# Attention in eleven batches of up to 1024 score columns, with several value stretches in one

## The edit

The eight heads of the first token tile become one batch of 1024 columns (two groups of four heads before), for the selected, the window and the DSA branch; the second tile keeps four heads to a batch. Fourteen batches become eleven. The values of several groups run in one stretch: at steps 2, 4, 7 and 10 instead of 1, 3, 4, 6, 8, 9, 11 and between the projections. The DSA values of the second tile get their own columns of the TO banks. Unit 13 is rounded and subtracted ahead of the loop, and one round of the top-k moves ahead of the split of unit 11.

```diff
-BATCHES = _nsa(0) + _nsa(1) + [("dsa", qt, g) for qt in range(2) for g in range(2)]
+BATCHES = [
+    ("sel", 0, 0), ("win", 0, 0), ("cmp", 0, 0),
+    ("sel", 1, 0), ("sel", 1, 1), ("win", 1, 0), ("win", 1, 1), ("cmp", 1, 0),
+    ("dsa", 0, 0), ("dsa", 1, 0), ("dsa", 1, 1)]
-VALUE_GROUPS = [(0, 1), (2, 3), (4,), (5, 6), (7, 8), (9,), (10, 11), (12, 13)]
-VALUES_AT = {1: 0, 3: 1, 4: 2, 6: 3, 8: 4, 9: 5, 11: 6}
+VALUE_GROUPS = [(0,), (1,), (2,), (3, 4), (5, 6), (7,), (8,), (9, 10)]
+VALUES_AT = {2: (0, 1, 2), 4: (3,), 7: (4, 5), 10: (6, 7)}
-SLOT_FREE = {5: 1, 7: 2, 10: 4, 12: 5}
+SLOT = {0: 0, 1: 1, 3: 2, 4: 3, 5: 0, 6: 1, 8: 2, 9: 0, 10: 1}
+SLOT_FREE = {5: 1, 6: 2, 8: 4, 9: 5}
 def heads_of(b):
-    return 8 if BATCHES[b][0] == "cmp" else 4
+    kind, qt, _ = BATCHES[b]
+    return 4 if kind != "cmp" and qt else 8
 # ScalarE, mixer
                     kcT[:, 0:N_CMP], turn_bank("cmpo")[:, 0:N_CMP], ACT.Copy, scale=0.5).then_inc(kc_done, 1)
+                split(l, at, 13)
                 exps(1)
...
-                    split(l, at, 2 * c + 1 + tok)
+                    if k:
+                        split(l, at, 2 * c + 1 + tok)
                     drain_gate(c, tok)
...
-                    if k in (5, 10):
-                        split_o("nsa", k // 10, ychi, 0)
+                    if k in (3, 8):
+                        split_o("nsa", k // 8, ychi, 0)
 # VectorE, mixer
                 dve.tensor_tensor(hid_t, hid_t, hid_v, ALU.mult).then_inc(gelu_inner, 1)
+                topk_round()
                 split(l, at, 11)
...
                 mask_and_max(1)
+                split(l, at, 13)
                 topk_round()
...
-                    weigh(k + 1)
-                    if k in (6, 8):
+                    if k + 1 < NB:
+                        weigh(k + 1)
+                    if k == 6:
                         topk_round()
-                    if k == 8:
+                    if k == 6:
                         selection_bias()
                     if k + LEAD < NB:
                         mask_and_max(k + LEAD)
-                    split(l, at, 2 * c + 1 + tok)
+                    if k:
+                        split(l, at, 2 * c + 1 + tok)
...
-                weigh(13)
...
 # TensorE, mixer
-                    pairs = range(4) if kind == "cmp" else range(2 * g, 2 * g + 2)
+                    pairs = range(4) if heads_of(b) == 8 else range(2 * g, 2 * g + 2)
...
-                    if k in VALUES_AT:
-                        strip_values(VALUES_AT[k])
+                    for n in VALUES_AT.get(k, ()):
+                        strip_values(n)
...
-                strip_values(7)
                 project(1, 0, ychi, yclo, 0)
```

## The program it belongs to

```python
for l in range(DEPTH):
    x = x + 0.5 * swiglu(rms_norm(x, ffn1_norm[l]), ...)
    h = rms_norm(x, mix_norm[l])
    (a_q, ..., merge_gate) = jnp.split(h @ w_in[l], offsets, axis=-1)
    y_a = dsa_mixer(...)    # 8 heads, keys picked by top-k of an index score
    y_b = pool_mixer(...)
    y_c = nsa_mixer(...)    # 8 heads: o = g0*compressed + g1*selected + g2*window
    g_a, g_b, g_c = jnp.split(jax.nn.sigmoid(merge_gate), 3, axis=-1)
    merged = g_a * (y_a @ proj_a[l]) + g_b * (y_b @ proj_b[l]) + g_c * (y_c @ proj_c[l])
    x = x + merged @ w_out[l]
    x = x + 0.5 * swiglu(rms_norm(x, ffn2_norm[l]), ...)
```

## Where the time went without the edit

| what | value |
|---|---|
| median of 3 runs | 1194.32 us (1194.15 to 1194.35) |
| profiled execution, its span | 1194.0 us, 1192.2 us |
| TensorE busy | 1177.6 us, 99% |
| VectorE busy | 979.5 us, 82% |
| ScalarE busy | 618.5 us, 52% |
| TensorE waits for VectorE's gates (L1231) | 1.0 us in 2 waits |
| TensorE waits for VectorE's wlo (L956) | 2.2 us in 2 waits |

### Its profile

One profiled execution on the slowest core, in us unless ns is written; L12 is line 12 of the kernel. 1 busy time (PEld: TensorE's weight loads), 2 busy tenths in 40 slices (PEclk: granted clock), 3 DMA queues, 4 the chain that ended last, 5 costly groups with the idle time before them and its releaser, 6 DMA issues.

```text
span 1192.2 us, 18931 instructions
## 1 busy us (share of the span) xinstructions
PE 1177.6 (99%) x6442; PEld 965.8 (81%) x6442; DVE 979.5 (82%) x2136; ACT 618.5 (52%) x1044; POOL 72.3 (6%) x151
## 2 busy tenths in 40 slices
PE   7999999999999999999999999999999999999997
PEld 6888888887778888888888888888877788888886
DVE  7988887676979698888788898775779796988886
ACT  6544446646664454544464444465666645444443
POOL 5300000420000000000000000024000000000000
PEclk9999999999999999999999999999999999999999
DMA  9655554552545455455565555545444354655554
GB/s 378 227 197 178 187 204 148 201 186 92 177 142 184 170 205 201 175 208 181 206 224 200 207 181 210 190 145 195 151 151 143 142 212 145 229 192 205 206 179 143
DMA packets 37143, 223.53 MB, mean 187 GB/s; under 512 B 6752, under 2 KB 9440, under 8 KB 11232
## 3 DMA queue, kind: packets, MB, share of 16 engines
q1 hardware_dynamic: 35360, 216.36, 50.9%
q10 hardware_dynamic: 1696, 6.43, 1.6%
q0 software_dynamic: 32, 0.00, 0.0%
HBM read 218.58 MB, written 1.05 MB: 184 GB/s over the span
## 4 chain that ended last, share of the span: by engine, by line
PE 89%; DVE 8%; issue 2%; ACT 1%; DMA 0%; DVEq 0%; ACTq 0%
PE G L1407 22%; PE G L1408 21%; PE G L1409 21%; DVE wlo L956 4%; PE TO L1409 3%; PE TO L1407 3%; PE TO L1408 3%; PE SC L1407 3%; PE SC L1409 3%; PE SC L1408 3%; PE SC L1627 2%; PE TO L1674 1%; PE TO L1423 1%; PE TO L1617 1%; DVE gates L1231 1%
## 5 line engine op out<-in xcount | busy, mean ns | idle before, releaser
L956 DVE TENSOR_TENSOR wlo<-raw,whi 128x1024 fp32r<-128x1024 f32 x396 | 469.1, 1226 | 99.3 <-ACT whi L581 97.4
L581 ACT ACTIVATE whi<-raw 128x1024 fp32r<-128x1024 f32 x396 | 397.4, 1053 | 254.8 <-PE G L1409 137.0
L1407 PE MATMUL G<-whi,xhi 128*128 128x512 f32 x1184 | 463.9, 392 | 3.2 <-DVE wlo L956 2.2
L1408 PE MATMUL G<-wlo,xhi 128*128 128x512 f32 x1184 | 457.5, 386 | 0.0
L1409 PE MATMUL G<-whi,xlo 128*128 128x512 f32 x1184 | 457.4, 386 | 0.0
L1407 PEld LDWEIGHTS G<-whi,xhi 128*128 128x128 f32 x1184 | 222.3, 188 | 56.0 <-DVE wlo L956 4.4
L1409 PEld LDWEIGHTS G<-whi,xlo 128*128 128x128 f32 x1184 | 222.4, 188 | 45.6
L1408 PEld LDWEIGHTS G<-wlo,xhi 128*128 128x128 f32 x1184 | 222.5, 188 | 42.7
L1044 DVE STREAM_TRANSPOSE shared_q<-shared_q 32x128 f32<-32x128 f32 x640 | 193.6, 303 | 8.3
L652 ACT ACTIVATE shared_q<-G,stat 128x256 f32<-128x256 f32 x88 | 41.8, 475 | 78.0 <-PE G L1409 75.4
L766 ACT ACTIVATE probs<-sm,stat 128x128 f32<-128x128 f32 (+1 forms) x96 | 42.6, 445 | 52.2 <-DVE stat L1184 52.2
(11 more groups left out here) (197 smaller groups left out, 982.0 us busy)
## 6 DMA issues: line engine op xcount, KB each, us to landing
raw<-stream SPq DMA_DIRECT2D x200, 1024.0 KB, 4.7
gates<-w_in ACTq DMA_DIRECT2D x2, 2048.0 KB, 8.8
z<-z SPq DMA_DIRECT2D x32, 64.0 KB, 4.3
x<-x_in SPq DMA_DIRECT2D x4, 256.0 KB, 5.7
raw<-stream SPq DMA_DIRECT2D x2, 512.0 KB, 5.2
small<-small_in ACTq DMA_DIRECT2D x2, 414.5 KB, 3.3
const<-const_in SPq DMA_DIRECT2D x1, 690.0 KB, 11.6
z<-zkv SPq DMA_DIRECT2D x32, 16.0 KB, 2.3
```

What stands on the lines that cost most here:

```text
L581: act.activation(whi[s][:, c], raw[s][:, c], ACT.Copy).then_inc(hi_done, 1)
L956: dve.tensor_tensor(wlo[s][:, c], raw[s][:, c], whi[s][:, c].bitcast(F32), ALU.subtract).then_inc(lo_done, 1)
L1407: pe.matmul(o, ahi, bhi, start=first, stop=False)
L1408: pe.matmul(o, ahi, blo, start=False, stop=False)
```

## Forecast, written ahead of the run

The prediction took TensorE, busy 99% of the span, to bound the kernel. A saving of 5 us less 4.4 us of new waits was given as about 1 us faster: 1193.2 us, range 1189.2 to 1196.2.

## Measured

New time over old: 1.0036, so close to no change.

The changed kernel took 1199.11 us (median of 7 runs, 1197.61 to 1199.83) against 1194.36 us before (7 runs): 1.0036 times the time before, 95% interval 1.0026 to 1.0046. It is 4.75 us slower. The profiled execution took 1199.11 us.

A forecast was written before the change was run, and what follows sets the result against it.

The forecast's parts named there:

- TensorE bounds the kernel: Where the change acts, TensorE is busy 99% of the span, so only its queue less any new wait there counts.
- Merging saves about 2 us a layer: In TensorE's queue, fewer score and value stretches and fewer breaks of the large products save about 2 us a layer.
- the wait for the gates: TensorE's 0.5 us wait once a layer should go, since VectorE no longer weighs a DSA batch after the loop.
- Scores and values: Score merges save 0.25 us for each of three; value stretches joining another save 0.15 us for each of four.
- A new wait of about 2.2 us a layer at unit 14: TensorE waits for VectorE's subtraction of unit 14, delivered at about 287.8 us; 4.4 us in all.
- the mask of the compressed batch: On VectorE in the first layer, it was to start near 280.6 us instead of 288.6.
- The earlier rounding of unit 13: Rounding unit 13 earlier does not cure the new wait of about 2.2 us in each layer.
- The other side: Full-width opening batches hold up unit 14 and the score banks over 4 us a layer: about 1197.5 us; slower, chance 0.16.

## Looking back

### Why the prediction was wrong

The main cause of the slowdown is that unit 14 reaches TensorE late in each layer. A unit is a 128x2048 block of weights that ScalarE rounds and VectorE subtracts before TensorE can use all of it. VectorE takes its work in program order, and its subtraction of this unit stands behind the weighing (the scaling and transposing) of the compressed batch, the one with 15 keys, which the merging moved from fifth place to third. That weighing waits for ScalarE's exponentials, and ScalarE, too, rounds the unit only behind them. With unit 14 alone moved ahead of the exponentials on both engines, and all else of the change kept, the kernel took 1193.1 us instead of 1199.1. With unit 14 alone made late in the kernel before, that kernel rose from 1194.4 to 1203.8 us.

- **TensorE bounds the kernel, and the change counts for its queue less the new waits.** Right: TensorE's waits grew by 5.7 us, its busy time fell by 0.6 and the span grew by 5.1. The busy time hides the gain, since a late unit lengthens it too: with unit 14 alone moved ahead it was 1174.5 us against 1177.6 before the change.
- **Merging saves about 2 us a layer, 5 us over two layers with the wait for the gates.** Right in kind, too high. The new waits and what follows them add 8.7 us in the two profiles (next point) while the span grew by 5.1, which leaves 3.6 us saved. With the two new waits removed the kernel took 1191.3 us, 3.1 us under the kernel before. Scores and values saved 0.6 and 0.8 us in the first layer, about as forecast. The wait for the gates, though, only fell from 0.5 to 0.3 us a layer, and with the two new waits removed TensorE still waited 0.3 us a layer for a later unit (16).
- **A new wait of about 2.2 us a layer at unit 14, 4.4 us in all.** This is the step that failed: the mechanism was named and placed rightly, but the term was half of what it cost, 8.7 us. Its own figures give 2.5 us and not 2.2 (delivered at 287.8, wanted 2.8 us after 282.5), and 5 less 4.4 is 0.6 us faster, not 1. It also had three things wrong or left out.
  - The wait itself was 2.48 and 2.44 us, and with the restart of TensorE behind it the first layer's chunk grew by 2.77 us (8.43 against 5.66 us). That the wait came out near 2.5 us is partly luck: both the delivery (TensorE went on at 288.95) and the time at which TensorE wanted the unit (286.3) came about 1 us later than forecast.
  - I had put the mask of the compressed batch near 280.6 us, in time for the next scores. It began at 281.51. Ahead of it VectorE waited 0.47 us for ScalarE and then subtracted the pooled rows (1.66 us) before it weighed the batch in front, and the scores then waited 0.81 us for the bank. The chunk ahead of them, with that wait, grew by 0.86 us in the first layer and 0.88 in the second. With unit 14 moved ahead the kernel took 1193.1 us; with that subtraction moved behind the mask as well it took 1191.3, 1.8 us less, and the wait was gone.
  - In the second layer the granted clock fell after the wait, to 0.57 of full speed over 878 to 882 us, and the chunk grew by 4.21 us (9.88 against 5.67) instead of 2.77: another 1.4 us.
  
  Together 2.77 + 4.21 + 0.86 + 0.88 = 8.7 us where the sum had 4.4. Of the 6.2 us between the forecast and the profiles (1.1 us faster, 5.1 us slower), this term is 4.3, the saving of 3.6 instead of 5 is 1.4, and the rounding of the sum is 0.5.
- **The earlier rounding of unit 13 does not cure the wait.** Right: with unit 13 back in the loop the kernel took 1199.08 us against 1199.11, no different, and unit 14 still came 2.2 us late in each layer.
- **The other side: slower if the wide batches in the opening hold up unit 14 and the score banks for over 4 us a layer, about 1197.5 us.** This is what happened, with 8.7 us over both layers, and a slower kernel had been given the smallest chance (0.16). How much of the lateness comes from the width of the batches and how much from the compressed batch's new place in the order was not measured apart. The rows for it were there: the mask was placed within 1 us of a point where TensorE would wait for it, and no margin was allowed.

The Trainium skill says on the page "TensorE: Matmul & The Clock Gate", section "Architectural detail: the array is 16× 32×32, not 1× 128×128", that ScalarE and VectorE are strictly first in, first out. The trace agrees: VectorE stood idle for 2.50 us and ScalarE for 3.37 us ahead of the compressed batch's work, while unit 14 came behind it in both programs; with unit 14 put first on both, it was subtracted in that idle time.

### What to carry to other kernels

When batches are merged, ask what the wider batch pushes back in each in-order queue, and put work that another engine is about to need into the idle time ahead of a wait, not behind it. Once the bounding engine's queue holds no slack, a gain of 2 us a layer can be lost, as here, to a single unit that is 2.5 us late. Reckon the restart and a possible fall of the clock with such a wait, and treat an event that you place within 1 us of its deadline as late.

### What was not expected of the hardware

A wait of TensorE of 2.2 to 3 us can bring the clock down behind it, and so cost more than its length and the restart, but not every time. After waits of 2.48 us (first layer) and 2.44 us (second layer) of the changed kernel the clock fell only in the second; with unit 13 back in the loop it fell after 2.17 us in the first and not after 2.16 us in the second; after waits of 2.97 us in the kernel before, with its unit 14 made late, it fell both times. Each fall made large products start 0.43 us apart instead of 0.23 for some 3 to 4 us. With unit 14 early in the changed kernel, TensorE still waited 0.8 us in each layer, and the clock around that wait stayed at 1.00.

The Trainium skill, page "TensorE: Matmul & The Clock Gate", section "What's actually happening", describes a gate with two states, half rate and full rate, which follow how busy TensorE has been. The trace agrees with two levels: starts 0.43 and 0.23 us apart. Such falls may also be why the changed kernel's runs lie apart, two at 1197.6 us and five from 1198.9 to 1199.8. The mean granted clock of those two is 0.998 of full speed and of the five 0.997, which fits one fall less in the two (a fall cost 1.4 us in the second layer); only one of the seven has a trace, so it is not shown.
